# Own projection units in quarters between the steps of the tiles

**Profiler page.** One profiled execution on the slowest core, in us unless ns is written; L12 is line 12 of the kernel. 1 busy time (PEld: TensorE's weight loads), 2 busy tenths in 40 slices (PEclk: granted clock), 3 DMA queues, 4 the chain that ended last, 5 costly groups with the idle time before them and its releaser, 6 DMA issues. The chain is left out here.

```text
span 442.5 us, 14881 instructions; the slowest of 8 cores (437.8 to 442.5 us)
## 1 busy us (share of the span) xinstructions
PE 415.8 (94%) x6426; PEld 355.9 (80%) x6426; DVE 325.9 (74%) x501; ACT 244.3 (55%) x410; POOL 163.5 (37%) x182
## 2 busy tenths in 40 slices
PE   5999999999998999999999999999998999999993
PEld 5688888888997888878888888888887788888882
DVE  0991955554489668877869687786679899999993
ACT  3961000000046356767766667758535888787871
POOL 2845887322266635556455354630310000000000
PEclk9699999999999999999999999999999999999997
DMA  7978202111131000312121121213316999999901
GB/s 195 320 255 283 90 0 96 49 47 49 47 100 44 3 3 5 81 40 82 46 59 53 50 58 51 80 47 116 98 49 228 269 311 349 340 324 315 362 24 47
DMA packets 17841, 56.04 MB, mean 127 GB/s; under 512 B 3952, under 2 KB 3952, under 8 KB 17776
## 3 DMA queue, kind: packets, MB, share of 16 engines
q1 hardware_dynamic: 17776, 55.09, 39.3%
HBM read 54.56 MB, written 0.52 MB: 124 GB/s over the span
## 5 line engine op out<-in xcount | busy, mean ns | idle before, releaser
L1243 DVE TENSOR_TENSOR w_lo<-w_raw,w_hi 128x1024 fp32r<-128x1024 f32 x72 | 86.2, 1232 | 4.2 <-ACT w_hi L655 1.3
L655 ACT ACTIVATE w_hi<-w_raw 128x1024 fp32r<-128x1024 f32 x72 | 75.1, 1060 | 14.3 <-PE bank L1950 8.8
L655 ACT ACTIVATE wu_hi<-w_raw 128x1024 fp32r<-128x1024 f32 x20 | 20.8, 1053 | 78.7 <-PE bank L1579 58.9
L956 POOL TENSOR_TENSOR wu_lo<-w_raw,wu_hi 128x512 fp32r<-128x512 f32 (+1 forms) x20 | 43.1, 2159 | 56.8 <-ACT wu_hi L655 56.6
L655 ACT ACTIVATE GX<-bank 128x512 f32<-128x512 f32 (+1 forms) x80 | 39.8, 549 | 14.0 <-PE bank L1632 13.8
L1019 POOL TENSOR_TENSOR ss<-ss,neg_half 128x1 f32<-128x1 f32 (+1 forms) x3 | 2.8, 926 | 110.1 <-DVE ss L1534 92.1
L1243 DVE TENSOR_TENSOR ET<-bank,level 128x256 f32<-128x256 f32 x80 | 29.9, 414 | 13.8 <-PE bank L1632 13.6
L1632 PE MATMUL bank<-ET,GX 64*64 64x64 f32 x1280 | 31.8, 222 | 3.7 <-ACT GX L655 2.0
L1197 DVE TENSOR_TENSOR z_tmp<-bank,rs1b 128x512 f32<-128x512 f32 x17 | 11.0, 687 | 31.5 <-PE bank L1579 31.4
L1632 PEld LDWEIGHTS bank<-ET,GX 64*64 64x64 f32 x1280 | 27.5, 134 | 8.1 <-ACT GX L655 7.1
L1632 PE MATMUL bank<-GX,ET 64*64 64x128 f32 (+1 forms) x1024 | 32.0, 259 | 1.1 <-DVE ET L1243 0.8
(11 more groups left out here) (252 smaller groups left out, 1053.2 us busy)
## 6 DMA issues: line engine op xcount, KB each, us to landing
w_raw<-in_w_rest SPq DMA_DIRECT2D x56, 512.0 KB, 9.3
w_raw<-in_w_units SPq DMA_DIRECT2D x20, 512.0 KB, 10.0
w_raw<-in_w_rest SPq DMA_DIRECT2D x128, 64.0 KB, 2.3
xs<-in_x_t SPq DMA_DIRECT2D x8, 512.0 KB, 11.4
x<-in_x_own SPq DMA_DIRECT2D x1, 512.0 KB, 3.6
gf_s<-in_g_final SPq DMA_DIRECT2D x1, 512.0 KB, 7.5
out<-y_out SPq DMA_DIRECT2D x2, 256.0 KB, 2.2
w2a_s<-in_w2a SPq DMA_DIRECT2D x1, 256.0 KB, 15.6
```

The lines of the kernel that those rows point to most:

```text
L655: return nc.scalar.activation(o, i, f, **kw)
L956: G.tensor_tensor(flat(wu_lo[n % UNIT_RING][:])[:, c], w_raw[n % RAW][:, c], flat(wu_hi[n % UNIT_RING][:])[:, c].bitcast(F32), ALU.subtrac ...
L1243: return V.tensor_tensor(o, a, b, op)
```

**Old kernel.**

| | before |
|---|---|
| median of 3 runs | 443.55 us |
| the profiled execution | 444.35 us |
| its span, slowest core | 442.5 us |
| spans of the 8 cores | 437.8 to 442.5 us |
| granted TensorE clock | 0.987 to 0.994 |
| PE busy | 415.8 us (94%) |
| PEld (weight loads) busy | 355.9 us (80%) |
| DVE busy | 325.9 us (74%) |
| ACT busy | 244.3 us (55%) |
| POOL busy | 163.5 us (37%) |

**Computes.**

```python
h = rms_norm(x, attn_norm_g)
z = h @ w_in                              # 1024 x 2560: q, ka, va, and the RWKV parts
attn = sliding_window_attention(q, ka, va, sinks)         # window 128, ALiBi, sinks
zs = zr + (shifted_by_one(zr) - zr) * rwkv_mu
rwkv = rwkv7_time_mix(r, k, v, w, a, g)   # per position, in order:
#   sa = S @ a_t;  S = S * w_t + sa b_t^T + v_t k_t^T;  y_t = S @ r_t
x = x + concat([attn, rwkv]) @ w_out
x = x + relu(rms_norm(x, mlp_norm_g) @ w_up)**2 @ w_down  # 1024 -> 4096 -> 1024
return rms_norm(x, final_norm_g)
```

**Modification.** The last eight own units (12 to 19) are taken out of the stretch ahead of the tiles. Each is cut into four quarters (p0 to p3, two of eight row blocks each), which are placed between the steps of tiles 0 to 5 by PE_FILL; their evictions (ev) and splittings (hi, lo, lh) go into the other engines' orders in the same way. They sum in bank 7, which the norm and transpose products use too. Full units 5 to 8 are cut into quarters (q0 to q3), with the first tile's lora, ssq and rx between them. The columns are reordered so that the decay and rate inputs (RWA) are unit 4 and the values (RV0) units 5 to 8. Some buffers move: 5 raw weight buffers instead of 9 at first, 4 spare ones free after the last full unit, and 7 more free for the last stage's weights after the last own unit; before, the first sixteen pieces were spread over the tiles. The orders of all engines are new.

```diff
-RK0, RV0, RWA = 0, 4, 8
+RK0, RWA, RV0 = 0, 4, 5
-RAW = 9
+RAW = 5
+SPARE = 4
 EXTRA = 7
+FIRST = 5
+IN_HEAD = 12
 PE_HEAD = [
-    ("proj", 9), ("proj", 10), ("lora", 0), ("proj", 11), ("ssq", 0), ("proj", 12), ("proj", 13), ("tr_v", 0),
-    ("proj", 14), ("rx", 0), ("proj", 15), ("proj", 16), ("proj", 17), ("proj", 18), ("lb", 0), ("ln", 0),
-    ("lora", 1), ("proj", 19), ("a0", 0), ("b0", 0), ("ssq", 1), ("lakv", 0), ("a1", 0), ("b1", 0),
-    ("tr_0", 0), ("a2", 0), ("b2", 0), ("rx", 1),
+    ("q0", 5), ("q1", 5), ("q2", 5), ("q3", 5), ("lora", 0), ("q0", 6), ("q1", 6), ("q2", 6), ("ssq", 0),
+    ("q3", 6), ("q0", 7), ("q1", 7), ("rx", 0), ("q2", 7), ("q3", 7), ("q0", 8), ("q1", 8), ("q2", 8),
+    ("q3", 8), ("proj", 9), ("proj", 10), ("tr_v", 0), ("ln", 0), ("lb", 0), ("lora", 1), ("proj", 11),
+    ("a0", 0), ("b0", 0), ("ssq", 1), ("a1", 0), ("b1", 0), ("tr_0", 0), ("b2", 0), ("a2", 0), ("rx", 1),
+    ("lakv", 0),
 ]
+PE_FILL = [
+    (("lb", 1), ("p0", 12)), (("lb", 1), ("p1", 12)), (("u0", 0), ("p2", 12)), (("u0", 0), ("p3", 12)),
+    (("lb", 2), ("p0", 13)), (("lb", 2), ("p1", 13)), (("u0", 1), ("p2", 13)), (("ln", 2), ("p3", 13)),
...
+    (("lb", 6), ("p0", 19)), (("lb", 6), ("p1", 19)), (("u0", 5), ("p2", 19)), (("u0", 5), ("p3", 19)),
+]
+MAKES["p0"] = [("own", 7)]
+            def own_quarter(i):
+
+                def products(n):
+                    u_ = unit_buffer(n)
+                    if i == 0:
+                        pe.wait_ge(wu_hi_ok, n + 1)
+                        wait_low(pe, n)
+                        wait_bank(pe, "own", n)
+                    for k in range(i * KT // 4, (i + 1) * KT // 4):
+                        for s, (w, a) in enumerate(((wu_hi, h_hi), (wu_hi, h_lo), (wu_lo, h_hi))):
+                            o = M(bank("own")[:, 0:2 * P], w[u_][:, k, :], a[:, TILES // 2 - 1, k, :],
+                                  start=k == 0 and s == 0, stop=k == KT - 1 and s == 2, skip_group_check=True)
+                    if i == 3:
+                        o.then_inc(filled("own"), 1)
+                return products
```

More of the change, by code:

```diff
@@ L70, with unit_buffer, buffer_before @@
 AHEAD = 2
+IN_HEAD = 12
+def unit_buffer(n):
+    return n % UNIT_RING if n < N_ALL else (n - N_ALL) % 2
+def buffer_before(n):
+    return n - UNIT_RING if n < N_ALL + 2 else n - 2
 WARM = 15
@@ L91 @@
     ("a3", 6), ("tr_1", 6), ("b3", 6), ("tr_v", 7), ("as0", 6), ("b4", 6), ("a4", 6), ("sc0", 7), ("lb", 7),
[6 rows of a table removed]
[6 rows of a table added]
 ]
 DVE_HEAD = [
[5 rows of a table removed]
[4 rows of a table added]
 ]
 DVE_TILE = [
-    ("ET3", 0), ("at", 1), ("ET4", 0), ("kt", 1), ("E0", 1), ("G0", 1), ("xw0", 2), ("aa0", 2), ("st0", 0),
-    ("ET0", 1), ("ssm", 2), ("xw2", 2), ("cs", 2), ("ET1", 1), ("dm", 2), ("t2", 2), ("kk", 2), ("k2", 2),
-    ("ET2", 1), ("st1", 0),
+    ("ET3", 0), ("k2", 1), ("ET4", 0), ("kt", 1), ("at", 1), ("E0", 1), ("G0", 1), ("st0", 0), ("xw0", 2),
+    ("ET0", 1), ("ssm", 2), ("aa0", 2), ("xw2", 2), ("cs", 2), ("ET1", 1), ("dm", 2), ("kk", 2), ("ET2", 1),
+    ("st1", 0), ("t2", 2),
 ]
@@ L134 @@
 ACT_TAIL = [
[8 rows of a table removed]
[8 rows of a table added]
 ]
 POOL_HEAD = [
[3 rows of a table removed]
+    ("lo", 6), ("kx", 0), ("lo", 7), ("rn", 0), ("dp", 0), ("aa2", 0), ("pcb", 0), ("lo", 8), ("lo", 9),
+    ("zero", 0), ("lo", 10), ("kka", 0), ("bt", 0), ("lo", 11), ("kx", 1), ("rn", 1),
 ]
 POOL_TILE = [
-    ("bt", 1), ("kx", 2), ("pca", 0), ("pcb", 1), ("Sd0", 0), ("Sd1", 0), ("rn", 2), ("aa2", 2), ("dp", 2),
-    ("kka", 2),
+    ("aa2", 1), ("dp", 1), ("kka", 1), ("bt", 1), ("pca", 0), ("kx", 2), ("pcb", 1), ("Sd0", 0), ("Sd1", 0),
+    ("rn", 2),
 ]
@@ L154, with in_order @@
 POOL_TAIL = [
-    ("bt", 7), ("pca", 6), ("pcb", 7), ("pca", 7), ("gg", 7), ("rt", 7), ("Sd0", 6), ("rk", 7), ("Sd1", 6),
-    ("Sd0", 7), ("bv", 7), ("var", 7),
-]
[L160 to L168, removed]
+    ("dp", 7), ("pca", 6), ("aa2", 7), ("kka", 7), ("pcb", 7), ("bt", 7), ("rt", 7), ("pca", 7), ("Sd0", 6),
+    ("rk", 7), ("Sd1", 6), ("gg", 7), ("bv", 7), ("Sd0", 7), ("var", 7),
+]
+PE_FILL = [
[8 rows of a table added]
+]
+DVE_FILL = [
[4 rows of a table added]
+]
+ACT_FILL = [
+    (("ksq", 1), ("hi", 12)), (("Vtok", 1), ("hi", 13)), (("TT", 1), ("hi", 14)), (("U1", 1), ("hi", 15)),
+    (("U1", 2), ("hi", 16)), (("ksq", 5), ("hi", 17)), (("R0", 4), ("hi", 18)), (("aa1", 6), ("hi", 19)),
+]
+POOL_FILL = [
+    (("bt", 1), ("lo", 12)), (("bt", 2), ("lo", 13)), (("pca", 1), ("lo", 14)), (("kka", 4), ("lo", 15)),
+    (("kka", 4), ("lo", 16)), (("pca", 4), ("lo", 17)), (("Sd1", 4), ("lo", 18)), (("kka", 6), ("lo", 19)),
+]
+def in_order(head, tile_steps, tiles, tail, fill):
+    out = []
+    for at in head + [(step, i + t) for i in range(tiles) for step, t in tile_steps] + tail:
+        out += [at] + [step for anchor, step in fill if anchor == at]
+    return out
+PE_ORDER = in_order(PE_HEAD, PE_TILE, PE_TILES, PE_TAIL, PE_FILL)
+DVE_ORDER = in_order(DVE_HEAD, DVE_TILE, DVE_TILES, DVE_TAIL, DVE_FILL)
+ACT_ORDER = in_order(ACT_HEAD, ACT_TILE, ACT_TILES, ACT_TAIL, ACT_FILL)
+POOL_ORDER = in_order(POOL_HEAD, POOL_TILE, POOL_TILES, POOL_TAIL, POOL_FILL)
 RU_BANKS, S_BANK = (4, 5), 6
@@ L186 @@
         MAKES[f"b{_k}"] = [(f"e{_g}_{_k}", _g) for _g in range(2)]
-FIRST_LORA = [("lora_w", 7), ("lora_a0", 3)]
 def made_by(step, t):
-    return FIRST_LORA if step == "lora" and t == 0 else MAKES.get(step, ())
-BANK = {name: b for makes in (*MAKES.values(), FIRST_LORA) for name, b in makes}
+    return MAKES.get(step, ())
+BANK = {name: b for makes in MAKES.values() for name, b in makes}
 BANK_USES = {b: [(name, t) for step, t in PE_ORDER for name, to in made_by(step, t) if to == b] for b in range(8)}
@@ L200 @@
 READER = {
-    "lora_w": ("xw0", 1, 1), "lora_a": ("aa0", 1, 1), "lora_a0": ("aa0", 1, 1), "ss": ("ssm", 1, 1), "rx": ("kk", 1, 1),
+    "lora_w": ("xw0", 1, 1), "lora_a": ("aa0", 1, 1), "ss": ("ssm", 1, 1), "rx": ("kk", 1, 1),
     "tr_0": ("KB_tok", 2, 1), "tr_1": ("KB_tok", 2, 2), "tr_v": ("V_tok", 1, 1),
@@ L231 @@
 EARLY = 7
-SLOTS = [2, 3, 4, 5, 6, 7, 8, 9, 10, 11, 0, 1, 12, 13, 14, 15]
+SLOTS = [5, 6, 7, 8, 0, 1, 2, 3, 4, 9, 10, 11, 12, 13, 14, 15]
 def slot_of(q):
@@ L252 @@
 TURN = 3
-SOON = 3
 def units_done(n, parts):
@@ L291, in build @@
         w_raw = [r(f"w_raw{i}", [P, D]) for i in range(RAW)]
+        SPARE_AT = r.at
+        w_raw += [r(f"w_raw{RAW + i}", [P, D]) for i in range(SPARE)]
         ZT_AT = r.at
@@ L340, in build @@
         GX = [[r(f"GX0{i}", both) for i in range(2)], []]
-        r.at = LATE_AT + 6 * KB4
+        r.at = LATE_AT + 4 * KB4
         GX[1] = [r(f"GX1{i}", both) for i in range(2)]
         ET = [[r(f"ET{b}{i}", square) for i in range(2)] for b in range(2)]
-        r.at = LATE_AT + 6 * KB4
+        r.at = LATE_AT + 4 * KB4
         m_hi = r("m_hi", [P, KT, P], F32R)
@@ L348, in build @@
         yc = r("yc", block)
+        r.at = LATE_AT + 8 * KB4
         at = [at0, r("at1", block)]
@@ L360, in build @@
         y_sq, bv = r("y_sq", block), r("bv", toks)
+        r.at = LATE_AT + 13 * KB4
         TT = [[r(f"TT{b}{i}", square) for i in range(2)] for b in range(2)]
-        r.at = LATE_AT + 18 * KB4
+        UNIT_3 = LATE_AT + 21 * KB4
+        r.at = UNIT_3
         R_s = [r(f"R_s{i}", square) for i in range(2)]
@@ L366, in build @@
         V_own = VU[OWN % 2][1]
-        r.at += 4 * HALF + 4 * HALF
         state = [r(f"state{i}", [P, PAIRS, HEAD]) for i in range(2)]
@@ L374, in build @@
         k_sq, b_raw = e1, rt
-        STAGE_2_END = r.at
         r = Region(RWKV_AT, LATE_AT)
@@ L382, in build @@
         MrkT[1] = r("MrkT1", block)
-        r = Region(RWKV_AT, LATE_AT)
+        r = Region(SPARE_AT, SPARE_AT + SPARE * KB4)
         rs_spread = r("rs_spread", [P, D])
@@ L395, in build @@
         rs1b = r("rs1b", [P, SEQ])
-        r = Region(STAGE_2_END)
+        r = Region(UNIT_3)
         wu_hi.append(r("wu_hi2", [P, KT, P], F32R))
@@ L401, in at_byte @@
             return nc.alloc_sbuf_tensor_at(name, [P, D], F32, offset=offset)
[L403 to L407, removed]
+        w_raw += [at_byte(f"w_raw{RAW + SPARE + i}", LATE_AT + KB4 * at_) for i, at_ in enumerate((6, 7, 16, 17, 18, 19, 20))]
         r = Region(ZT_AT + KB4, ZT_AT + 9 * KB4)
@@ L438, in build @@
         consts_in, x_own_in_ok, gf_in = sem("consts_in"), sem("x_own_in_ok"), sem("gf_in")
-        raw_in = [sem(f"raw_in{i}") for i in range(RAW + EXTRA)]
+        raw_in = [sem(f"raw_in{i}") for i in range(RAW + SPARE + EXTRA)]
         wu_hi_ok, low_pool, low_v, low_half_v, w_hi_ok = (
@@ L474, in wait_read @@
                 eng.wait_ge(m_lo_ok, MIX_READ[name])
+            elif name == "own":
+                eng.wait_ge(dve_read, units_done(t + 1, 2))
             else:
@@ L506, in unit_bank, with own_bank @@
             return ps[6 + h] if n == 2 else ps[2 * (n % 2) + h]
+        def own_bank(n):
```

(107 more changed lines are left out.)

**Predicted.** PE was taken to bound the kernel, dense in the full units but with short holes in the tiles. From 443.55 us, 26.6 us removed ahead of the tiles and 16 us added in them gave 433 us, range 426 to 443 us.

**After the run.** The edit cost 1.1% of the run time.

The change made the kernel slower: 448.86 us (448.24 to 449.13, 4 runs) against 443.93 us (443.42 to 444.52, 4 runs) before, a ratio of 1.0109 with a 95% interval of 1.009 to 1.0127, or 4.9 us. It is clear of the noise, though it is little more than 1%; the forecast was 433 us.

What follows compares the result with a forecast made beforehand.

Steps and rivals of the forecast that it cites:

- 32 quarters: Tiles 0 to 5: the eight moved units return as quarters of 0.9 us each, 28.8 us of PE in all.
- 3.4 us of holes in each 20 us: Tiles: weight loads cover 16.61 of 20 us, so about 3.4 us are short holes in the PE, ACT, DVE chain.
- 13 of the 28.8 us: Six tiles: about 13 us of the quarters fall into holes; the rest, about 16 us, lengthens the tiles.
- DVE's 5 us of free time in 20: Tiles: evictions and splittings add about 1.5 us per tile to DVE, which has 5 us free in 20.
- A quarter was put at 0.9 us: Tiles, on PE: 6 matmuls, 0.72 us, with a hand-over of about 0.17 us make 0.9 us.
- 24.5 us of units: Stretch ahead of the tiles: moving eight own units, 3.06 us each with hand-over, takes 24.5 us from it.
- 2.1 us of idle time: Ahead of the tiles: idle 2.1 us goes too, as the first tile's preparation runs beside the last four full units.
- What follows the tiles: Last stage: it should simply start earlier, since its first sixteen pieces can still land before it; no size given.
- The prediction's slower case: Tiles: quarters fill no hole, all 28.8 us are added, time about 446 us; chance 0.14 for slower.
- the quarters hold PSUM bank 7 from the norm and transpose products: Tiles: one reason in the slower case why quarters would fill no hole; no size or chance of its own.

**Why the prediction was wrong.**

**The main cause.** The kernel took 448.86 us instead of the forecast 433 us, because the tile stage is bound by PE (TensorE), and the moved work is PE's. In the six tiles PE was busy for 105.7 us and idle for 8.5 us before, and busy for 132.4 us and idle for 9.5 us after (medians over the cores). The eight units need 192 matmuls of 0.12 us, 23 us, wherever they stand, and the tiles grew by 27.5 us (114.4 to 141.9 us), while the stretch ahead of them shrank by 24.0 us. When 176 of the 192 moved matmuls were left out, the six tiles took 123.3 instead of 141.9 us: 18.6 us of the 27.5 hang on these matmuls. The growth divides as follows, each row one kernel. Taken in another order the steps would come out somewhat differently: the full splittings cost 2.0 us without the 176 matmuls, and 3.3 us with them.

| six tiles, medians over the cores | us | step | PE busy | PE idle |
|---|---|---|---|---|
| kernel before | 114.4 | | 105.7 | 8.5 |
| new tile orders, no unit in the tiles | 115.6 | +1.2 | 107.1 | 8.7 |
| with 16 single matmuls, evictions, splittings of 32 columns | 121.3 | +5.7 | 112.6 | 9.1 |
| with full splittings | 123.3 | +2.0 | 111.3 | 12.5 |
| with the other 176 matmuls: the change | 141.9 | +18.6 | 132.4 | 9.5 |

**Where PE's room was read from: the step that failed.** The prediction moved the eight units as 32 quarters, put at 28.8 us of PE in all. It took the share of the weight loads, 16.61 of 20 us in the tiles, for the share in which PE had work, counted 3.4 us of holes in each 20 us, and let 13 of the 28.8 us fall into them. The full units ahead of the tiles, where PE runs matmul after matmul and is busy for 10.00 of 10 us, show loads for 8.27 us. So 83% can be what a dense stretch shows, and the load share alone does not tell how much room there is. PE's idle time, 8 us in the six tiles, was the better bound. Filler matmuls added evenly to the old tiles, with nothing else changed, show it: of 24.8 us the tiles absorbed 7.2 us and grew by 17.6 us, PE's idle time fell from 8.0 to 3.5 us, and the load share rose to 89%. The Trainium skill, Perfetto Trace Analysis, section Identifying the Most-Contended Engine, says to judge TensorE's headroom by MFU (the share of peak FLOP/s) and the LDWEIGHTS busy share rather than by the matmuls' busy share. For the LDWEIGHTS share this case's trace does not agree: the load share was 83% both in the full units, which have no idle time, and in the tiles, which have 7%, and the room that the filler found, 7.2 us of 24.8, was near the idle time.

**Why not even those 7 us were had.** In the change, the 192 matmuls need 23 us, 26.5 us with 18 hand-overs of 0.19 us (the gap where PE goes over to another step's matmuls), and the tiles grew by 27.5 us. The splittings of the moved weights use up part of the room: with them cut to 32 columns the tiles took 138.6 us, 3.3 us less, and PE's idle time was 6.5 instead of 9.5 us. One splitting, the longest, was seen to keep DVE (VectorE) for 1.77 us ahead of a result that PE waited 1.62 us for. The prediction had looked at DVE's 5 us of free time in 20 and taken it for enough. Free time of an engine does not help when its order is fixed and the added step stands before one that the chain needs. DVE also stood still for 12.5 us in the tiles until the last quarters of the eight units were done, because its order has their evictions there; what this cost was not tested by itself. With the new orders and no unit in the tiles they took 1.2 us more than before, which is less than the cores differ among themselves.

**What else was right and what was not.** A quarter was put at 0.9 us, and takes 0.91 us. The units did leave the head, the stretch ahead of the tiles: it was to lose 24.5 us of units and 2.1 us of idle time, 26.6 us, and lost 24.0 us. The idle time stayed: PE still stands still for 2.8 us on core 6 between the last full unit and the scaled norm of tile 1, from which the six tiles are counted, after 3.15 us before. What follows the tiles was to start earlier. It started later, since the tiles took back more than the head gave, but it ran nearly as before (164.8 and 165.8 us from the last norm on); that 1 us is not explained.

**The other side, as forecast.** The prediction's slower case, at 0.14, had the quarters fill no hole, with all 28.8 us added and 446 us. This is nearly what happened: PE's idle time in the tiles did not fall, it rose by 0.9 us. 448.86 us is 3 us above that case: 2.6 us less taken from the head, 1 us more in the rest, 1.3 us less added to the tiles, and 0.4 us more for the kernel before (443.93 us instead of 443.55); some 0.4 us more is not accounted for. One of its reasons was that the quarters hold PSUM bank 7 from the norm and transpose products. This was not tested by itself, but the trace of the change speaks against it: no wait of a step for an eviction of these units shows on any core, and the one wait of a quarter for another reader of bank 7 is 0.2 us. The 5.7 us step above includes it too, and 5.5 us of that step are busy time of PE. With the four quarters of each unit at one place the ratio to before was 1.0098, against 1.0109, so the cutting did not matter: PE was busy for 2.3 us less in the tiles and idle for 2.6 us more.

**What to carry to other kernels.**

Before work is moved into a stage as filler, take the room in it from the bounding engine's idle time, and compare every other measure with what it reads in a stretch that is known to be dense. Work of the bounding engine that moves from one busy stretch to another can gain little more than the idle time that it fills, here 8 us at most in the tiles; a filler of known length in the unchanged kernel measures that room directly. And what comes with the work on other engines, here the splitting of weights, must not stand ahead of a step that the chain waits for.

**What the runs showed of the hardware.**

Short pauses of PE had a price beyond themselves on some cores. In the head of the changed kernel three of the eight cores (0, 1 and 7) fell to half clock, 1.2 GHz, for about 3 us, after two pauses of 0.9 and 1.1 us that the other five had too. From the step behind the second pause to the norm of tile 1 these three took 12.1 to 12.3 us and the others 10.8 us, so the fall cost 1.3 to 1.5 us; the slowest core, core 6, was not among them. The windows of core 0:

```profile
123.00:125.00 2.00, 1.30 (x11) 1.10 (x10) 2.00 (x1) 1.97 (x6) 2.00 (x2) 1.00 0.11 45
125.00:127.00 2.00, 0.69 (x8) 0.48 (x9) 2.00 (x3) 1.63 (x4) 1.37 (x2) 0.92 0.00 0
127.00:129.00 2.00, 2.00 (x76) 2.00 (x80) 1.93 (x5) 1.09 (x3) 0.94 (x1) 0.50 0.03 8
129.00:131.00 2.00, 2.00 (x49) 1.76 (x41) 1.93 (x7) 0.55 (x1) 0.00 (x0) 0.73 0.49 94
131.00:133.00 2.00, 2.00 (x19) 2.00 (x18) 2.00 (x6) 0.00 (x0) 0.00 (x0) 1.00 0.42 168
```

PE was busy for 1.99 of the 4 us from 123 to 127 us, at whose end the clock began to fall, and ran on at 0.50 though it was then busy all the time. On core 6, with 2.00 of 4 us busy from 125 to 129 us, the clock stayed at 1.00. The Trainium skill, Perfetto Trace Analysis, section Matmul Optimizations, says that the matmul engine scales its power with utilization and that matmuls should therefore run back to back in batches; this trace agrees, with 0.50 granted right after the pauses on these three cores, and shows that the same program may or may not be hit.
